# A hybrid decoder step: attention values stationary, probabilities moving, softmax sums applied once per head pair

**Trace summary.** How to read it: one execution, slowest core, us unless ns; L and a number is a source line. 1 busy time by engine, 2 the same in 40 slices (tenths; PEclk the granted TensorE clock), 3 DMA queues, 4 the chain that set the end, 5 groups by cost and what they waited for, 6 DMA issues and landing times.

```text
span 1727.3 us, 31401 instructions
## 1 busy us (share of the span) xinstructions
PE 1666.5 (96%) x11555; PEld 1589.0 (92%) x11555; DVE 1217.2 (70%) x1897; ACT 663.1 (38%) x997; POOL 799.7 (46%) x402
## 2 busy tenths in 40 slices
PE   7989999999999989998899998999999999999999
PEld 5958899999999888877899998999999999999999
DVE  5569999999899845545443477777777765755555
ACT  4764642223211276665112354344444444211110
POOL 2504771445787623331121216666666666643331
PEclk9999999999999989999999999999999999999999
DMA  5221112111766433324243322212222222522222
GB/s 199 76 80 38 37 43 93 53 59 49 242 230 207 129 111 99 98 78 148 95 135 136 111 66 106 74 73 84 74 73 84 86 73 110 219 89 98 98 78 98
DMA packets 66980, 178.34 MB, mean 103 GB/s; under 512 B 15387, under 2 KB 15515, under 8 KB 66763
## 3 DMA queue, kind: packets, MB, share of 16 engines
q1 hardware_dynamic: 56786, 140.91, 24.8%
q10 hardware_dynamic: 9392, 32.10, 4.9%
q0 software_dynamic: 720, 4.29, 0.6%
HBM read 141.79 MB, written 35.58 MB: 103 GB/s over the span
## 4 chain that ended last, share of the span: by engine, by line
PE 76%; DVE 11%; ACT 4%; issue 3%; SPq 2%; POOL 2%; DMA 1%; ACTq 0%; DVEq 0%; POOLq 0%
PE PS L660 17%; PE PS L1081 16%; PE PS L1145 11%; PE PX L1081 6%; PE PS L1003 5%; PE PS L1049 5%; PE PS L948 4%; PE PX L1145 4%; PE PS L918 2%; DVE S L2138 2%; DVE M L2136 2%; PE PX L931 2%; DVE LD L2118 2%; PE PS L983 1%; PE PS L763 1%
## 5 line engine op out<-in xcount | busy, mean ns | idle before, releaser
L660 PE MATMUL PS<-XH,WHI 128*128 128x346 f32 (+1 forms) x984 | 322.0, 327 | 5.7 <-POOL WLO L1772 4.4
L660 PE MATMUL PS<-XL,WHI 128*128 128x346 f32 (+1 forms) x984 | 318.7, 324 | 0.0
L660 PE MATMUL PS<-XH,WLO 128*128 128x346 f32 (+1 forms) x984 | 318.0, 323 | 0.0
L1772 POOL TENSOR_TENSOR WLO<-WRAW,WHI 128x1024 fp32r<-128x1024 f32 x58 | 143.7, 2477 | 324.1 <-ACT WHI L1173 324.0
L2138 DVE MATCH_REPLACE8 S<-M,S 128x1024 f32<-128x1024 f32 (+3 forms) x224 | 206.0, 926 | 0.0
L660 PEld LDWEIGHTS PS<-XH,WHI 128*128 128x128 f32 x984 | 187.0, 190 | 15.6 <-issue 9.1
L2136 DVE MAX8 M<-S 128x8 f32<-128x1024 f32 (+3 forms) x224 | 200.7, 932 | 0.4
L660 PEld LDWEIGHTS PS<-XH,WLO 128*128 128x128 f32 x984 | 187.2, 190 | 0.0
L660 PEld LDWEIGHTS PS<-XL,WHI 128*128 128x128 f32 x984 | 187.1, 190 | 0.0
L2394 DVE TENSOR_TENSOR HY<-HY,PS 128x344 f32<-128x344 f32 x198 | 100.9, 513 | 79.2 <-PE PS L1145 79.2
L1145 PE MATMUL PS<-FH,DLO 128*128 128x344 f32 x396 | 126.7, 320 | 0.0
(11 more groups left out here) (363 smaller groups left out, 4546.6 us busy)
## 6 DMA issues: line engine op xcount, KB each, us to landing
WRAW<-wtiles SPq DMA_DIRECT2D x49, 512.0 KB, 3.6
KR<-cache_k SPq DMA_DIRECT2D x64, 256.0 KB, 3.0
RING<-cache_v SPq DMA_DIRECT2D x64, 256.0 KB, 3.0
ffn_act<-TG ACTq DMA_DIRECT2D x22, 516.0 KB, 2.7
FRAW<-ffn_act SPq DMA_DIRECT2D x11, 1032.0 KB, 7.0
RAWG<-wtiles SPq DMA_DIRECT2D x22, 512.0 KB, 3.7
RAWV<-wtiles SPq DMA_DIRECT2D x22, 512.0 KB, 4.4
DRAW<-wdown SPq DMA_DIRECT2D x11, 1024.0 KB, 5.0
```

Of the source, the lines that this page charges most:

```text
L660: last = nc.tensor.matmul(PS[b][:, c, 0:n], w[b][:, kk, :], x[:, kk, t0 + c * n:t0 + (c + 1) * n], start=(kk == 0 and p == 0), stop=(kk == ...
L1772: nc.gpsimd.tensor_tensor(WLO[b][:, :, :], WRAW[b][:, :, :], WHI[b][:, :, :].bitcast(F32), ALU.subtract).then_inc(w_lo[b], 1)
```

**Starting point.**

| | before |
|---|---|
| median of 3 runs | 1732.56 us |
| profiled execution: its own time, its span | 1729.13 us, 1727.3 us |
| TensorE busy over the span | 1666.5 us (96%) |
| attention, 616.6 to 812.6 us: busy of TensorE, VectorE, ScalarE, GpSimd | 188.35, 101.16, 130.24, 51.26 of 196.00 us |
| the stretch behind it, 812.6 to 834.0 us: TensorE busy | 14.06 of 21.40 us |
| granted TensorE clock in these two stretches (share of full speed) | 0.96, 0.84 |

**Reference program.**

```python
def sparse_softmax(q, kg, vg, valid):
    logits = jnp.einsum('bqhd,bqkhd->bqhk', q, kg) * (HEAD_DIM ** -0.5)
    logits = jnp.where(valid[:, :, None, :], logits, -jnp.inf)
    p = jax.nn.softmax(logits, axis=-1)
    return jnp.einsum('bqhk,bqkhd->bqhd', p, vg)
...
    attn = attend(q, k, v, qi, wi, ki).reshape(B, T, ATTN_DIM)
    ...
    mixed = jax.nn.sigmoid(ga) * (attn @ w_o_attn) + jax.nn.sigmoid(gc) * (conv_out @ w_o_conv)
    h = x + mixed @ w_merge
```

**Change tried.** The operands of the values' product change places: the values (64 columns) are stationary and the turned probabilities (128 columns) move, so the output comes with features on partitions. Products of even and odd key tiles go to the two 64-row halves of one PSUM bank, in turn, and VectorE copies one half out and adds the other (the first block has one key tile, and only the copy). The division is taken out of `out`: the row sums of a pass are kept in `SUMQ`, turned by one transposition, inverted by VectorE, written to memory and read back spread over 64 partitions for each head (`RS2`), ahead of the next pass's pages, and GpSimd multiplies the pass's output with them. The fourth pass's sums are spread by TensorE instead (`spread`). ScalarE and GpSimd split three of the four feature tiles into high and low during the fourth pass. The last block's 9 turned tiles go to one PSUM bank and are copied at once, where they took three batches; the raw probabilities have three buffers, where they had two. The transpositions behind the attention are gone, and the first output products are issued by part as their operands come. The core of the diff (`...` marks what is left out):

```diff
-        PB = [at(f"PB{b}", [P, TP], 97920 + b * R) for b in range(2)]
+        PB = [at(f"PB{b}", [P, TP], o) for b, o in enumerate((97920, 97920 + R, 172736))]
...
-        AT = at("AT", [P, NB, 512], 183232)
+        AO = at("AO", [P, 4, TP], 183232)
+        RS2 = at("RS2", [P, NB * P], 172736 + R)
+        SUMQ = at("SUMQ", [P, 4 * 18], 168640)
+        SROW = at("SROW", [2 * NB, P], 168928)
...
-        px_out = [t[:, 2, 32:32 + HD] for t in PS]
-        at_banks = (PX[0], PX[1], PS[0][:, 0, :], PS[0][:, 2, :])
-        px_dec = [t[:, 2, 96:352] for t in PS]
+        px_out = [t[:, 2, 32:32 + P] for t in PS]
+        px_dec = [t[:, 2, 160:416] for t in PS]
...
+        TN, TQ = [4] * 8 + [NB], [P] * 8 + [32]
...
-            for k0 in range(0, KT_N[b], 4):
-                mine.append((_n, k0, min(4, KT_N[b] - k0)))
+            for k0 in range(0, KT_N[b], TN[b]):
+                mine.append((_n, k0, min(TN[b], KT_N[b] - k0)))
...
             value_pages(0)
             for i in range(1, 4):
-                sp.wait_ge(a_pv, NU * (i - 1) + VALUES[1] + 1 + FREE)
+                sp.wait_ge(a_rc, i)
+                sp.dma_start(sums_d[i - 1].rearrange("e (b q) -> (e b) q", b=NB), SROW[:, :]).then_inc(s_io, 16)
+                sp.wait_ge(s_io, 48 * (i - 1) + 16)
+                if i > 1:
+                    sp.wait_ge(a_norm, i - 1)
+                for e in range(2):
+                    sp.dma_start(RS2[e * HD:(e + 1) * HD, :], sums_d[i - 1, e:e + 1, :].to_broadcast([HD, NB * P])).then_inc(s_io, 16)
+                sp.wait_ge(a_pv, NU * (i - 1) + VALUES[-1] + 1 + FREE)
                 value_pages(i)
...
                 for t, k0, nk in BATCHES[u]:
                     pe.wait_ge(a_ta, NBAT * i + t - 1 + FREE)
-                    pe.sem_inc(held, 1)
+                    if t == 2 and i > 0:
+                        pe.wait_ge(a_rc, i)
                     for kt in range(k0, k0 + nk):
-                        w = min(P, S_W[b] - kt * P)
-                        last = nc.tensor.transpose(PX[t % 2][0:w, (kt - k0) * P:(kt - k0) * P + ROWS[b]],
-                                                   PB[u % 2][0:ROWS[b], kt * P:kt * P + w], CK[0:ROWS[b], C_ID:C_ID + ROWS[b]])
+                        w, q0 = min(P, S_W[b] - kt * P), (kt - k0) * TQ[b]
+                        last = nc.tensor.transpose(PX[t % 2][0:w, q0:q0 + ROWS[b]], PB[u % 3][0:ROWS[b], kt * P:kt * P + w],
+                                                   CK[0:ROWS[b], C_ID:C_ID + ROWS[b]])
+                    if t == 0 and i > 0:
+                        last = nc.tensor.transpose(PX[0][0:NU, P:2 * P], SUMQ[:, NU * (i - 1):NU * i], CK[:, C_ID:C_ID + P])
                     last.then_inc(a_tm, 1)
 
             def pv(u, i, extra=None):
...
                 pe.sem_inc(held, 1)
-                for kt in range(KT_N[b]):
-                    w = min(P, S_W[b] - kt * P)
-                    v = VLAST[:, e * HD:(e + 1) * HD] if kt == 8 else VT[0:w, kt, ds(i * P + e * HD, HD)]
-                    last = nc.tensor.matmul(px_out[u % 2][0:ROWS[b], :], PTB[u % 2][0:w, kt, 0:ROWS[b]], v,
-                                            start=(kt == 0), stop=(kt == KT_N[b] - 1))
+                n, r = KT_N[b], ROWS[b]
+                for kt in range(n):
+                    w, g = min(P, S_W[b] - kt * P), HD * ((kt + e + 1) % 2)
+                    v = VLAST[:, e * HD:(e + 1) * HD] if kt == 8 else VT[0:w, kt, i * P + e * HD:i * P + (e + 1) * HD]
...
+            def spread(b):
+
+                dst = PX[1][:, 0:LR] if b == 8 else PS[1][:, b // 4, b % 4 * P:(b % 4 + 1) * P]
+                for e in range(2):
+                    last = nc.tensor.matmul(dst[e * HD:(e + 1) * HD, :],
+                                            SUMQ[0:ROWS[b], 3 * NU + NB * e + b:3 * NU + NB * e + b + 1].to_broadcast([ROWS[b], HD]),
+                                            CK[0:ROWS[b], C_ID:C_ID + ROWS[b]], start=True, stop=True)
+                return last
+
+            pe.wait_ge(a_rc, 4)
+            pe.wait_ge(a_ta, 4 * NBAT + FREE)
+            for b in range(NB):
+                last = spread(b)
+            last.then_inc(d_at, 1)
+            pe.wait_ge(d_o, 2)
+            for j in range(4):
                 for q in range(2):
-                    pe.wait_ge((o_m0, o_m1)[q], m)
-                    out_part(b, q).then_inc(mm[b] if q else o_ps, 1)
-
-
-            pe.wait_ge(a_o, 4 * NU + FREE)
-            for t in range(NB):
-                if t >= 4:
-                    pe.wait_ge(at_l, t - 3)
-                for j in range(4):
-                    last = nc.tensor.transpose(at_banks[t % 4][:, j * P:j * P + ROWS[t]], AT[0:ROWS[t], t, j * P:(j + 1) * P],
-                                               CK[0:ROWS[t], C_ID:C_ID + ROWS[t]])
-                last.then_inc(at_t, 1)
-                if t == 3:
-                    pe.wait_ge(d_o, 2)
-                    for j in range(4):
-                        for q in range(2):
-                            last = nc.tensor.matmul(PS[0][:, 1, 8 * j + 4 * q:8 * j + 4 * q + 4], OD[q][:, j * P:(j + 1) * P],
-                                                    CK[:, C_OH:C_OH + 4], start=True, stop=True)
-                    last.then_inc(d_at, 1)
-                    pe.wait_ge(co_l, 3)
-                    pe.wait_ge(co_lp, 1)
-                    pe.wait_ge(w_lo[1], 22)
-                    out_part(1, 1)
-            pe.wait_ge(at_l, NB + 1)
-            out_part(1, 0).then_inc(mm[1], 1)
+                    last = nc.tensor.matmul(PX[0][:, 8 * j + 4 * q:8 * j + 4 * q + 4], OD[q][:, j * P:(j + 1) * P],
+                                            CK[:, C_OH:C_OH + 4], start=True, stop=True)
+            last.then_inc(d_at, 1)
+            pe.wait_ge(w_lo[1], 22)
+            pe.wait_ge(at_h, 3)
+            pe.wait_ge(at_lp, 3)
+            for c in range(2):
+                out_chunk(1, 0, c, 0, 3)
+            pe.wait_ge(at_l, 1)
+            out_chunk(1, 0, 2, 0, 3)
+            pe.wait_ge(a_norm, 4)
+            for kk, (done, n) in enumerate(((co_l, 1), (co_l, 2), (co_lp, 1), (co_l, 3))):
+                pe.wait_ge(done, n)
+                for c in range(NCH):
+                    last = out_chunk(1, 1, c, kk, kk + 1)
+            last.then_inc(o_ps, 1)
+            pe.wait_ge(at_l, 2)
+            for c in range(NCH):
+                last = out_chunk(1, 0, c, 3, 4)
+            last.then_inc(mm[1], 1)
...
-            def t_evac(u, i):
+            def t_evac(u, i, sums=False):
                 u, i = unit(u, i)
                 b, e = UNITS[u]
                 for t, k0, nk in BATCHES[u]:
                     act.wait_ge(a_tm, NBAT * (i + 1) + t + 1)
+                    if sums:
+                        nc.scalar.copy(SROW[:, :], PX[0][0:NU, P:2 * P]).then_inc(a_row, 1)
                     act.wait_ge(a_pv, NU * i + u - 1 + FREE)
-                    _t_copy(nc.scalar.copy, PTB[u % 2], PX[t % 2], k0, nk, S_W[b], ROWS[b], a_ta)
+                    src = PX[t % 2][:, 0:nk * TQ[b]].rearrange("p (t q) -> p t q", t=nk)[:, :, 0:ROWS[b]]
+                    nc.scalar.copy(PTB[u % 2][:, k0:k0 + nk, 0:ROWS[b]], src).then_inc(a_ta, 1)
 
...
-                                     accum_out=SM[0:ROWS[b], 36 + u:37 + u]).then_inc(a_exp, 1)
+                                     accum_out=SUMQ[0:ROWS[b], ds(NU * i + NB * e + b, 1)]).then_inc(a_exp, 1)
+
+            def attention_high(j):
+
+                act.wait_ge(a_norm, j + 1)
+                if j == 0:
+                    act.wait_ge(k_saved, 16)
+                nc.scalar.copy(AH[:, j, 0:TPR], AO[:, j, 0:TPR]).then_inc(at_h, 1)
...
             attend(3, True)
-            act.wait_ge(a_pv, 4 * NU + FREE)
             hi(1, 21)
 
-            act.wait_ge(a_o, 4 * NU + FREE)
-            act.wait_ge(k_saved, 16)
+            act.wait_ge(d_at, 2)
+            nc.scalar.copy(AH[:, :, TPR:T], PX[0][:, 0:32].rearrange("p (j t) -> p j t", j=4)).then_inc(at_h, 1)
             act.wait_ge(v_saved, 32)
             for j in range(4):
+                if j == 2:
+                    act.wait_ge(a_norm, 4)
+                    nc.scalar.copy(AH[:, 3, 0:TPR], AO[:, 3, 0:TPR]).then_inc(at_h, 1)
                 act.wait_ge(slab_in[j], 16)
                 nc.scalar.copy(COH[:, j, C0:T], CRAW[j][:, C0:T]).then_inc(co_h, 1)
-            for t in range(NB):
-                act.wait_ge(at_t, t + 1)
-                w = P if t < 8 else NMETA
-                nc.scalar.copy(AH[:, :, t * P:t * P + w],
-                               at_banks[t % 4][:, :].rearrange("p (j t) -> p j t", j=4)[:, :, 0:w]).then_inc(at_h, 1)
-            act.wait_ge(d_at, 1)
-            nc.scalar.copy(AH[:, :, TPR:T], PS[0][:, 1, 0:32].rearrange("p (j t) -> p j t", j=4)).then_inc(at_h, 1)
-            nc.scalar.mul(AH[:, :, T:TP], CK[:, 0:32].rearrange("p (j t) -> p j t", j=4), 0.0).then_inc(at_h, 1)
-
 
             for m in range(8):
...
```

(153 more changed lines are left out.)

12 lines of the change are left out of this document (6 added, 6 removed).

**Outcome.** The edit saved 2.4% of the run time.

The changed kernel takes 1691.31 us (median of 4 runs, 1690.33 to 1691.6) where the kernel before takes 1732.24 us (median of 4): a ratio of 0.9762, 95% interval 0.9744 to 0.9779, or 41 us. On a second chip it took 1691.22 us against 1729.1 us, a ratio of 0.9776 (0.976 to 0.9792). The profiled execution took 1691.21 us with a span of 1689.4 us, 37.9 us under the span before.

A forecast was written before the change was run, and what follows sets the result against it. TensorE was taken to bound the kernel in attention (busy 188.35 of 196.00 us). 17 us in the passes plus 8 us behind them make 25 us: 1732.6 less 25 is 1707.6 us, range 1690 to 1730 us.

The forecast's parts named there:

- The product's own size: Values' product in attention: 576 full-block instructions fall from about 118 to 70 ns, saving 28 us of TensorE's work.
- the two halves overlap: Values' product: neighbouring column groups overlap, so alternating halves bring an instruction to 60 to 90 ns, taken as 70.
- Not all of it shortens the passes ... I count 17 us: Attention passes: of the 28 us of TensorE's work saved, only 17 us shorten the passes.
- the chain through maximum, exponential, turn and copy: Attention passes: the chain from logits to the values stays, one reason for counting 17 us instead of 28 us.
- VectorE's second read: Attention passes: VectorE reads PSUM a second time in each unit, another reason for counting 17 us; no size of its own.
- Behind the passes: 8 us forecast: Behind the attention, 812.6 to 834.0 us: transpositions, waits for divided decode values and the 2.61 us AL chain go; 8 us gained.
- VectorE's low parts: Behind the attention: the convolution's low parts, 5.65 us, remain, with a multiplication and one more low part, about 2 us each.
- The removed transpositions: Behind the attention: the 36 transpositions on TensorE go, about 4 us.
- The way to the other side: Values' product: halves don't overlap, 288 products cost 107 us for 68, kernel about 1763 us; slower by over 0.2%: chance 0.12.

**Why the prediction was right, and where it fell short.**

The prediction gave 1707.6 us, 1690 to 1730 us, faster with a chance of 0.83. The kernel took 1691.3 us: the direction was right and the time lies inside the range, by 1.3 us. The forecast gain was 25 us, the measured one 41 us.

**What made the kernel faster.** Four parts, none of them the most of it. Put back one at a time, the product's old operands cost 14.2 us, the last block's three batches 15.0 us, the two buffers 7.0 us, and the unsplit issue behind the passes 8.6 us. That is 45 us for a gain of 38 us beside the same runs of the kernel before, so they overlap a little. In the four passes, 25.3 us shorter, TensorE is busy for 24.7 us less: about 16 to 18 us are the cheaper product (its old operands alone brought 17.6 us of busy time back, 2 us of it clock), and about 6 us are stretches at half clock that are gone. The new batch and buffer keep TensorE fed: with the fast product kept, but three batches and two buffers back, TensorE stood idle for 20.0 us and the passes took 196.5 us, against 9.0 us and 174.7 us in the changed kernel and 9.6 us and 200.0 us before. That is the main finding: the cheaper product shortened the passes by 25.3 us together with the new hand-overs, and by 3.5 us without them. VectorE's further 16.5 us of work are in that 3.5 us too, and no run takes them out. Nor was the product undone beside three batches; beside two buffers alone it was still worth 11.5 us.

**The product's own size: right by its line, too large for TensorE.** The prediction took 118 ns for an old instruction and 70 ns for a new one, and 28 us for the 576 instructions of the full blocks. The line's busy time fell from 83.3 to 54.3 us, but 25.2 us of these 29.0 us are the full blocks and 3.8 us the last one, which the prediction had not counted. From one start to the next an old instruction took 107 ns and a new one 73 ns. And the line's busy time overlaps that of its neighbours: with the old operands alone put back, the line took 28.2 us more and TensorE as a whole only 17.6 us.

**Its reason, that the two halves overlap, is borne out.** With all tiles in one 64-row half of PSUM an instruction took some 0.12 us, the line was busy for 85.7 us and the kernel took 1717.6 us (one run), 26.4 us more than with alternating halves. The Trainium skill, in "TensorE: Matmul & The Clock Gate", Part 3 (packing small matmuls), says that small products in different tiles of the array run concurrently, and that the PSUM partition where the output starts picks the column tile. These runs agree, 73 ns against some 0.12 us. They do not part this from the other thing that alternating changes, that neighbouring products no longer add to the same place in PSUM.

**"Not all of it shortens the passes ... I count 17 us": the step that failed.** The passes are 25.3 us shorter. For the product alone 17 us is about right, since with its old operands the passes took 16.5 us more. But that is luck: the prediction took 11 us off for the chain through maximum, exponential, turn and copy, and for VectorE's second read, while TensorE's idle time hardly differed between the two (9.0 and 7.9 us); what was smaller was the saving itself. What failed is what it put at nothing, without a reason: two parts of the diff. One batch for the last block spares TensorE a wait for a bank that ScalarE frees only behind the next unit's exponential (1.67 us in one block of the run with three batches), and is worth 15.0 us beside the new product. In the kernel before these waits came to 4.7 us, with three batches and the new product to 8.9 us, so part of this is a wait that the faster product would have brought. The third buffer takes away VectorE's wait for the turn (29.8 us in all before, 1.8 us after), and is worth 7.0 us. What VectorE's 16.5 us of further work cost, the other thing that the prediction feared, was not tried alone.

**The clock, missing from the sum.** The mean granted clock in the passes rose from 0.96 to 0.99. Length times the missing share is 8.0 us before and 1.7 us after, so by this estimate about 6 us of the 25 us came from fewer stretches at 1.2 GHz; a second profile of the changed kernel lost 5.3 us, so it may be less. The one batch keeps them away: with three batches back the clock of the passes was 0.95 (9.4 us), with the product or the buffer back 0.98. So some 4 to 8 us of what the batch is worth are clock. Which idle time makes the clock fall stays open: it fell behind stretches in which TensorE worked 1.4 of 2 us, but also in one of 1.83 of 2 us behind full ones, and it stayed in one where TensorE worked 0.82 of 2 us.

**Behind the passes: 8 us forecast, 10.7 us measured** up to the end of the first output tile, and 4.1 us after it. The prediction took VectorE's low parts (5.65 us) to stay in the way. They are out of it: TensorE begins with 27 products whose operands were split during the fourth pass, and has no gap. With the products issued only when all operands are there, TensorE stood for 8.35 us and the kernel took 1699.8 us, 8.6 us more. The removed transpositions, which the prediction priced at 4 us, are thus the smaller part, about 2 us together with the early splits. Of the 4.1 us, 1.4 us are a wait of TensorE that is gone, and the rest stays open.

**The way to the other side** would have been a pair of instructions at 0.37 us if the halves didn't overlap, for a time of 1763 us. Without overlap a pair took 0.24 us and the kernel 1717.6 us, so the price was set too high. The pairs of the decode logits, from which it came, each follow a change of form and a pause of 0.17 us in the loads; in the values' product the pause comes once before a group.

Open too is how the batch, the buffer and the product share out exactly. Single undoings cost more than the whole together, and two profiles of the changed kernel differ by 3 us in the length of the passes, with where the clock falls.

**What to carry to other kernels.**

When the busiest engine gets a cheaper instruction, compare the engine's whole busy time and not only the line's: here the line fell by 29 us, and undoing the product alone gave TensorE 17.6 us back. Then list the waits that lie just behind it and see whether they go in the same change: with the old batches and buffers the passes were 3.5 us shorter, with the new ones 25.3 us. With a stationary operand of 64 columns, send neighbouring products to different halves of PSUM; turned round without that, the kernel took 1717.6 us, 12 us more than with the old operands. A small last block can be dear for its hand-overs and for the clock, not for its work, and products issued in the order in which their operands come hide what another engine still has to make.

**What the runs showed of the hardware.**

- fp32 products at full clock, from one start to the next: with 128 stationary and 64 moving columns 107 ns an instruction; with 64 stationary and 128 moving columns 73 ns when neighbours go to alternating halves of PSUM, and some 0.12 us when all go to one half.
- TensorE's weight loads stood for 0.17 us where the form changed between two pairs (`128*64` and `24*64` in the decode logits). Before the groups of the values' product such pauses ("issue") came to 10.2 us with 64 stationary columns and to 3.7 us with 128.
- TensorE at half clock behind short idle times: in the run with three batches it was busy 1.37 and 1.38 of 2 us in two neighbouring stretches, and the granted clock was 0.68 in the second and then 0.50 while it worked without a gap. By length times missing clock such stretches cost 1.7 to 9.8 us of the passes, depending on the kernel. In the changed kernel a stretch of 0.82 us of work in 2 us passed at full clock.
